# Column tiles for the short row tile, paired scores, and value products with the values as weights, in a two-layer streaming encoder

**Profiler page.** One profiled execution on the slowest core, in us unless ns is written; L12 is line 12 of the kernel. 1 busy time (PEld: TensorE's weight loads), 2 busy tenths in 40 slices (PEclk: granted clock), 3 DMA queues, 4 the chain that ended last, 5 costly groups with the idle time before them and its releaser, 6 DMA issues.

```text
span 1506.5 us, 31470 instructions
## 1 busy us (share of the span) xinstructions
PE 1349.0 (90%) x13871; PEld 921.2 (61%) x13871; DVE 466.6 (31%) x1125; ACT 281.8 (19%) x694; POOL 165.7 (11%) x216
## 2 busy tenths in 40 slices
PE   6999999996999999948999998989997899999970
PEld 3655445546888898924444454434554789988860
DVE  3047883223001000025345552234544101000006
ACT  2012332210000000012344431122311000000013
POOL 0033210001000000020111221110000100000004
PEclk9898889895999999978999998999987899999995
DMA  9300100008999999872000401011004999999944
GB/s 281 120 9 5 61 2 1 28 32 294 354 400 405 394 399 395 337 281 98 21 15 8 171 15 42 21 65 58 28 15 186 318 393 405 400 395 396 390 135 163
DMA packets 72920, 283.80 MB, mean 188 GB/s; under 512 B 19694, under 2 KB 23838, under 8 KB 64587
## 3 DMA queue, kind: packets, MB, share of 16 engines
q1 hardware_dynamic: 56190, 237.94, 41.2%
q0 software_dynamic: 9216, 31.11, 5.9%
q10 hardware_dynamic: 7372, 12.65, 2.4%
HBM read 257.20 MB, written 24.48 MB: 187 GB/s over the span
## 4 chain that ended last, share of the span: by engine, by line
PE 79%; DVE 8%; issue 7%; DMA 3%; POOL 2%; ACT 1%; ACTq 0%; POOLq 0%; SPq 0%; DVEq 0%
PE bank L1004 23%; PE bank L762 17%; PE bank L933 10%; PE bank L1018 6%; PE bank L1022 5%; PE bank L858 3%; PE bank L889 3%; PE bank L990 2%; PE bank L779 2%; PE bank L867 2%; DVE h L1781 1%; PE bank L942 1%; POOL slot L1920 1%; PE bank L769 1%; DVE xT L1418 1%
## 5 line engine op out<-in xcount | busy, mean ns | idle before, releaser
L1004 PE MATMUL bank<-arena,slot 128*64 128x96 f32 x8192 | 354.5, 248 | 9.7 <-issue 9.5
L1004 PEld LDWEIGHTS bank<-arena,slot 128*64 128x64 f32 x8192 | 344.8, 138 | 17.3 <-issue 14.1
L762 PE MATMUL bank<-slot,xT 128*128 128x512 f32 (+1 forms) x640 | 300.4, 626 | 0.9 <-issue 0.9
L762 PEld LDWEIGHTS bank<-slot,xT 128*128 128x128 f32 (+1 forms) x640 | 114.9, 184 | 160.5 <-issue 159.2
L1018 PE MATMUL bank<-slot,arena 128*32 128x384 f32 x1536 | 174.1, 488 | 2.2 <-ACT arena L1292 2.0
L1022 PE MATMUL bank<-slot,arena 128*32 128x128 f32 (+1 forms) x1024 | 174.0, 327 | 0.2 <-issue 0.2
L933 PE MATMUL bank<-slot,normed 128*128 128x512 f32 (+1 forms) x320 | 150.1, 626 | 0.9 <-ACT normed L1254 0.5
L1765 DVE TENSOR_TENSOR arena<-arena,bank 128x384 f32<-128x384 f32 x32 | 17.7, 554 | 358.6 <-ACT arena L1284 358.6
L1022 PEld LDWEIGHTS bank<-slot,arena 128*32 128x32 f32 x1024 | 108.9, 110 | 20.6 <-issue 1.9
L933 PEld LDWEIGHTS bank<-slot,normed 128*128 128x128 f32 (+1 forms) x320 | 57.9, 186 | 79.8 <-issue 78.7
L858 PE MATMUL bank<-arena 64*128 64x128 f32 (+4 forms) x240 | 85.6, 499 | 3.3 <-DVE stats L1529 1.6
(11 more groups left out here) (171 smaller groups left out, 1163.0 us busy)
## 6 DMA issues: line engine op xcount, KB each, us to landing
slot<-in_moe_w SPq DMA_DIRECT2D x96, 2048.0 KB, 17.5
slot<-in_w_in_odd SPq DMA_DIRECT2D x6, 2048.0 KB, 11.0
expert_rows<-arena ACTq DMA_DIRECT2D x32, 288.0 KB, 9.7
slot<-in_w_in_even SPq DMA_DIRECT2D x3, 2048.0 KB, 15.9
slot<-in_w_out_even SPq DMA_DIRECT2D x2, 2048.0 KB, 10.4
normed_rows<-slot POOLq DMA_DIRECT2D x8, 512.0 KB, 2.9
out<-arena POOLq DMA_DIRECT2D x16, 256.0 KB, 2.3
slot<-in_w_out_odd SPq DMA_DIRECT2D x2, 2048.0 KB, 8.6
```

The source lines that it names most:

```text
L762: last = nc.tensor.matmul(b[0:ROWS[t], 0:n], xT[:, k, tok(t)], w[:, k, 0:n], start=(k == 0), stop=(k == KC - 1))
L1004: last = nc.tensor.matmul(bank[c:c + P // 2, b, CAP * m:CAP * m + CAP], weights(w[par])[:, k, P * m + c:P * m + c + P // 2], xgT[:, par, k ...
```

**Timings so far.**

| what | value |
|---|---|
| time, median of 3 runs | 1511.06 us (1510.57 to 1515.34) |
| profiled execution: time, span | 1508.31 us, 1506.5 us |
| busy over the span | TensorE 1349.0 us (90%), VectorE 466.6 (31%), ScalarE 281.8 (19%), GpSimd 165.7 (11%) |
| chain that ended last | TensorE 79%, VectorE 8%, issue 7%, DMA 3% |
| 113 to 150 us, sparse attention | TensorE 35.18 us busy, VectorE 26.83, granted clock 0.82 |
| 150 to 188 us | TensorE 35.80, VectorE 31.82, clock 0.87 |
| 188 to 226 us | TensorE 34.58, VectorE 30.67, clock 0.82 |
| 300 to 650 us, experts of layer 0 | TensorE 329.24, DMA share 0.87, clock 0.95 |
| 760 to 800 us, stick-breaking attention | TensorE 38.24, VectorE 20.04, clock 1.00 |
| 1040 to 1080 us, differential attention | TensorE 40.00, VectorE 21.35, clock 1.00 |
| 1160 to 1440 us, experts of layer 1 | TensorE 267.14, DMA share 0.97, clock 0.97 |

**Reference program.**

```python
def dsa_attend(...):                      # layer 0
    ...
    sc = jnp.where(valid[:, :, None, None, :], sc, NEG_INF)
    p = jax.nn.softmax(sc, axis=-1)
    o = jnp.einsum('btgrk,btkgd->btgrd', p.astype(vs.dtype), vs)
...
def sb_attend(q, q_pos, *, k, v, k_pos):  # layer 1
    z = jnp.einsum('bthd,bshd->bhts', q, k).astype(jnp.float32) * dh ** -0.5
    causal = (k_pos[None, :] < q_pos[:, None])[None, None]
    lb = jnp.where(causal, jax.nn.log_sigmoid(-z), 0.0)
    suffix = lax.cumsum(lb, axis=3, reverse=True) - lb
    a = jnp.where(causal, jnp.exp(jax.nn.log_sigmoid(z) + suffix), 0.0)
    o = jnp.einsum('bhts,bshd->bthd', a.astype(v.dtype), v)
...
    y = jnp.concatenate([c_out, d_out], axis=-1) @ w_out
```

**Modification.** The 32-row tile's projections and output products of 512 columns are split into four products of 128 columns, which write to four 32-partition strips of the bank; their readers gather the four strips. The product u goes over 272 columns twice, sample tokens included. The scores of an even and an odd head are issued back to back. In the sparse and the stick-breaking attention the values become the weights and the turned probabilities the moving operand, an even head writing partitions 0 to 63 and an odd one 64 to 127 of the output, which is feature-major; the output transposes go, and ScalarE copies the output from PSUM into the mixed features. The sparse attention's division by the row sum moves to the probabilities: a reciprocal on VectorE and a product on GpSimd for each head ahead of the transpose. The ring of turned probabilities has four places in place of two for these two mechanisms.

```diff
+def tail_blocks(c, n):
+
+    return [(slice(DEC * (i // P), DEC * (i // P) + DEC), slice(i, i + P)) for i in range(c, c + n, P)]
...
+    if mech == "diff":
+        return [(t, hd, 0), (t, hd, 1)]
+    return [(t, hd, 0), (t, hd + 1, 0)] if hd % 2 == 0 else []
...
+        def probT_of(mech, n):
+
+            if mech in TILED and n % 4 >= 2:
+                return probT_more[:, n % 2]
+            return probT[:, n % 2]
...
                 for k in range(KC):
-                    last = nc.tensor.matmul(b[0:ROWS[t], 0:n], xT[:, k, tok(t)], w[:, k, 0:n],
-                                            start=(k == 0), stop=(k == KC - 1))
+                    if t == NT - 1 and n == 512:
+                        for part, cols in tail_blocks(0, n):
+                            last = nc.tensor.matmul(b[part, 0:P], xT[:, k, tok(t)], w[:, k, cols],
+                                                    start=(k == 0), stop=(k == KC - 1))
+                    else:
+                        last = nc.tensor.matmul(b[0:ROWS[t], 0:n], xT[:, k, tok(t)], w[:, k, 0:n],
+                                                start=(k == 0), stop=(k == KC - 1))
                 last.then_inc(bank_filled, 1)
...
-                        last = nc.tensor.matmul(b[:, :], weights(S_U)[:, k, P * f:P * f + P], xT[:, k, 0:SEQ],
-                                                start=(k == 0), stop=(k == KC - 1))
-                    last.then_inc(bank_filled, 1)
-                b = fill(("us",))
-                for f in range(4):
-                    for k in range(KC):
-                        last = nc.tensor.matmul(b[:, DEC * f:DEC * f + DEC],
-                                                weights(S_U)[:, k, P * f:P * f + P], xT[:, k, SEQ:NTOK],
-                                                start=(k == 0), stop=(k == KC - 1))
-                last.then_inc(bank_filled, 1)
+                    for i in range(2):
+                        b = fill(("u", f, i))
+                        xT_ready(0, 2 if i == 0 else NT - 1)
+                        for k in range(KC):
+                            last = nc.tensor.matmul(b[:, 0:HALF], weights(S_U)[:, k, P * f:P * f + P],
+                                                    xT[:, k, HALF * i:HALF * i + HALF],
+                                                    start=(k == 0), stop=(k == KC - 1))
...
-                    for c in range(2 if mech == "diff" else 1):
-                        b = fill((mech, "s", t, hd, c))
+                    both = [(hd, c, fill((mech, "s", t, hd, c))) for t, hd, c in scores_at(mech, g)]
+                    for hd, c, b in both:
...
+                    if mech not in TILED:
+                        values_of(mech, t, [hd])
+                    elif hd % 2 == 1:
+                        values_of(mech, t, [hd - 1, hd])
...
+                for hd in heads_:
+                    taken(pe, (mech, "pT", t, hd))
+                out = bank[:, NB + tile % 2, :]
+                for i, (vb, kr) in enumerate(blocks):
+                    for hd in heads_:
+                        pT = probT_of(mech, head_no(mech, t, hd))[0:kr, i, 0:r]
+                        first, last = i == 0, i == len(blocks) - 1
+                        if mech in TILED:
+                            c = HD * (hd // 4 if mech == "dsa" else hd)
+                            vals = vdsa if mech == "dsa" else vodd
+                            o, f = HD * (hd % 2), P * (hd // 2)
+                            ins = nc.tensor.matmul(out[o:o + HD, f:f + r], vals[0:kr, vb, c:c + HD], pT,
+                                                   start=first, stop=last)
                         else:
-                            taken(pe, (mech, "v", t))
-                        if t == NT - 1:
-                            pe.wait_ge(vrow_in, {"dsa": 32, "sb": 64, "diff": 96}[mech])
-                    taken(pe, (mech, "pT", t, hd))
-                    vals, w, c = {"dsa": (vdsa, HD, HD * (hd // 4)), "sb": (vodd, HD, HD * hd),
-                                  "diff": (vodd, P, P * hd)}[mech]
-                    out = bank[:, NB + tile % 2, :]
-                    for i, (vb, kr) in enumerate(blocks):
-                        last = nc.tensor.matmul(out[0:r, w * hd:w * hd + w], probT[0:kr, n % 2, i, 0:r],
-                                                vals[0:kr, vb, c:c + w], start=(i == 0),
-                                                stop=(i == len(blocks) - 1))
-                    last.then_inc(out_filled, 1)
+                            ins = nc.tensor.matmul(out[0:r, P * hd:P * hd + P], pT,
+                                                   vodd[0:kr, vb, P * hd:P * hd + P], start=first, stop=last)
+                        if last:
+                            ins.then_inc(out_filled, 1)
...
+                    w = weights(slots[k // 4], 4)[:, k % 4, 512 * j:512 * j + 512]
+                    if t == NT - 1:
+                        for part, cols in tail_blocks(0, 512):
+                            last = nc.tensor.matmul(b[part, 0:P], mixT[:, k, tok(t)], w[:, cols],
+                                                    start=(k == 0), stop=(k == KC - 1))
+                    else:
+                        last = nc.tensor.matmul(b[0:ROWS[t], :], mixT[:, k, tok(t)], w,
+                                                start=(k == 0), stop=(k == KC - 1))
...
+                ring = 4 if mech in TILED else 2
+                if n >= ring:
+                    act.wait_ge(out_filled, n + 1 - ring)
+                pT = probT_of(mech, n)
...
-                                             accum_out=rowsum[0:r, n % 16:n % 16 + 1]).then_inc(prob_ready, 1)
+                                             accum_out=rowsum[0:r, n % 16:n % 16 + 1]).then_inc(sel_exp, 1)
...
-                    read(nc.scalar.copy(mixT[:, f:f + 4, tok(t)], src))
+                    tile = tiles_before[mech] + t
+                    act.wait_ge(out_filled, head_no(mech, t, HEADS[mech] - 1) + 1)
+                    src = bank[:, NB + tile % 2, :].rearrange("p (f n) -> p f n", f=4)[:, :, 0:r]
+                    nc.scalar.copy(mixT[:, f:f + 4, tok(t)], src).then_inc(mix_written, 1)
...
+            def inverse_of(t, hd):
+
+                r, n = ROWS[t], head_no("dsa", t, hd)
+                dve.wait_ge(sel_exp, n + 1)
+                nc.vector.reciprocal(rinv[0:r, n % 16:n % 16 + 1], rowsum[0:r, n % 16:n % 16 + 1])\
+                  .then_inc(inverse, 1)
+
             def step_A(mech, g):
                 count = HEADS[mech]
                 if g < NT * count:
                     t, hd = divmod(g, count)
                     scores_of(mech, t, hd)
-                    if mech == "dsa" and t + 1 < NT:
-                        select_rounds(t + 1, 2 * hd, 2 * hd + 2)
+                if mech == "dsa" and 0 <= g - 1 < NT * count:
+                    inverse_of(*divmod(g - 1, count))
+                if g < NT * count and mech == "dsa" and t + 1 < NT:
+                    select_rounds(t + 1, 2 * hd, 2 * hd + 2)
...
-                if mech == "dsa":
-                    c = 8 * (t % 2)
-                    link(nc.vector.reciprocal(rinv[0:r, c:c + 8], rowsum[0:r, c:c + 8]))
-                    tt(o.rearrange("p (h d) -> p h d", h=8), out.rearrange("p (h d) -> p h d", h=8),
-                       rinv[0:r, c:c + 8].unsqueeze(2).broadcast_to([r, 8, HD]), ALU.mult)\
-                      .then_inc(out_read, 1)
-                elif mech == "sb":
-                    nc.vector.tensor_copy(o, out).then_inc(out_read, 1)
...
+            def scaled(t, hd):
+
+                r, nk, n = ROWS[t], keys_at(t)[1], head_no("dsa", t, hd)
+                pool.wait_ge(inverse, n + 1)
+                p = prob_of("dsa", n)[0:r, 0:nk]
+                nc.gpsimd.tensor_scalar(p, p, rinv[0:r, n % 16:n % 16 + 1], None, ALU.mult).then_inc(prob_ready, 1)
+
             def step_A(mech, g):
+                if mech == "dsa" and 0 <= g - 1 < 8 * NT:
+                    scaled(*divmod(g - 1, 8))
...
```

More of the change, by code:

```diff
@@ L19 @@
 NTOK = SEQ + DEC
+HALF = NTOK // 2
 NKEY = SEQ + PAST + DEC
@@ L73, with scores_at, scores_of_step @@
 LN_EXP_SET = 6
+TILED = ("dsa", "sb")
 LAG = {"dsa": 2, "sb": 3, "diff": 2}
+def scores_at(mech, g):
+    t, hd = divmod(g, HEADS[mech])
+    if mech == "diff":
+        return [(t, hd, 0), (t, hd, 1)]
+    return [(t, hd, 0), (t, hd + 1, 0)] if hd % 2 == 0 else []
+def scores_of_step(mech, g):
+    t, hd = divmod(g, HEADS[mech])
+    return [(t, hd, c) for c in range(2 if mech == "diff" else 1)]
 def schedule():
@@ L198, in schedule, with bank_plan @@
     return placed
-def bank_plan(steps):
+def bank_plan(steps, scores_at):
     plan = []
@@ L207, in bank_plan @@
         elif kind == "u":
-            plan += [(("u", f), "act") for f in range(4)]
-            plan += [((x,), "act") for x in ("us", "hist", "pool_p", "pool_s")]
+            plan += [(("u", f, i), "act") for f in range(4) for i in range(2)]
```

(128 more changed lines are left out.)

45 lines of the change are left out of this document (16 added, 29 removed).

**After the run.** New time over old: 0.9599, so faster.

The changed kernel takes 1450.86 us (median of 4 runs, 1449.02 to 1452.85); the ratio to the kernel before is 0.9599, 95% interval 0.9574 to 0.9624. That is a gain of 60 us where 105 were forecast, and 5 us above the top of the range.

The account below looks back on a forecast made before the run. TensorE was taken as the limit in the attention stretches outside the experts. Five savings summed to 131 us, less 25 us for VectorE and latency, about 105 us gained: 1406 us predicted, between 1378 and 1446.

Parts of the forecast that it names:

- The TensorE sum: In the attention stretches outside the two expert stretches: five removals of TensorE time, together 131 us.
- the 32-row tail: Projections and output products of the 32-row tile, 90 us in all, become four 128-column tiles each, saving about 55 us.
- The paired scores: Attention scores: issued in pairs, eighty at 0.34 us less each save 27 us.
- The value products: Attention values as weights, a pair 0.23 us against 0.62: 31 us for 80 pairs, some 6 us for the tail tile.
- The halves of u: Product u: its separate sample columns cost 9.3 us, of which some 7 us go.
- The output transposes: Attention output: 40 transposes go, some 5 us.
- 25 us of its saving: Sparse attention: given back to VectorE's selection load with a reciprocal per head, and to latency of GpSimd's scaling in the chain.
- The alternative that the forecast named: Scaling chain and paired fills stall TensorE 3.3 us per sparse head, only 49 us saved: 1594 us; slower had chance 0.02.

**Why the prediction was right in its sum and wrong in what reaches the end.**

The change was forecast to take 131 us of TensorE work away, to lose 25 us of that to waits, and to bring 1406 us in a range of 1378 to 1446. It came to 1450.86 us, a ratio of 0.9599 (0.9574 to 0.9624): the direction was right, the size was not.

**The main cause.** In the sparse attention the division by the row sums moved ahead of the transpose, one reciprocal on VectorE and one product on GpSimd for each head, and TensorE then waited for it, 39.4 us in 18 waits by the profile. From the first sparse score to the last value product TensorE's busy time fell from 205.5 to 170.5 us, yet the stretch grew from 212.9 to 220.4 us. With the division left out that stretch took 194.1 us and the kernel 1426.82 us; with the sparse value products alone put back as they had been, 202.4 us and 1429.71 us. So the part of the change that concerns the sparse attention's values made the kernel about 20 us slower, and the other parts carry the gain. With the whole division moved to ScalarE the kernel took 1430.55 us: even then the new value products there are no gain over the old ones.

**The TensorE sum.** It was close: 117.9 us measured for 131 forecast. The terms below are busy times of single groups of products, which overlap at their borders, and so add up to more than TensorE's busy time fell, to 133 us. Term by term: the 32-row tail, forecast 55 us, gave 63 (60.0 and 27.8 us of projections and output products became 17.3 and 7.4). The Trainium skill, "TensorEngine Tiling (Array Packing)", section "Theoretical Speedup", gives up to 4x for a small dimension of at most 32; the trace agrees, with 0.94 us of a 512-column product becoming 0.27, 3.5 times. The paired scores, forecast 27 us, gave 32 (85.6 to 53.7). That this came near is in part luck: the forecast had set unpaired scores of several widths, 0.92 us each, beside paired ones of 384 columns alone, 0.58. The value products, forecast 37 us, gave 26: they were priced at the experts' pace, but a pair here takes 29.1 / 80 = 0.36 us and not 0.23. The halves of u, forecast 7 us, took 31.9 us where 29.3 + 9.3 had stood, 6.7 less. The output transposes, forecast 5 us, gave 5.

The pairs' price shows in their groups, in the timeline of the changed kernel from 125 to 305 us (start, time; a pair is four records):

```profile
185.46 0.66 PE L936 MATMUL bank<-slot,arena 128*64 128x128 f32 x8
...
194.61 1.54 PE L936 MATMUL bank<-slot,arena 128*64 128x128 f32 x12
...
228.36 0.88 PE L936 MATMUL bank<-slot,arena 128*64 128x128 f32 x12
239.74 1.09 PE L936 MATMUL bank<-slot,arena 128*64 128x128 f32 x16
```

Two, three and four pairs at a granted clock of 1.00 take 0.66, 0.88 and 1.09 us: a pair more costs 0.22 us, as priced, but each group costs some 0.2 us besides, and there are 32 of them. The group at 194.61 us ran at 0.50, the lower level, and took 1.54 us.

**What fails to reach the end.** This is the step that failed: the forecast took TensorE for the limit of the attention and gave back only 25 us of its saving, to VectorE's load and to latency; the trace shows 117.9 - 57.4 = 60.5 us. Of them 42.5 us are new idle time in the sparse stretch (7.4 to 49.9), where the whole of TensorE's saving was lost. The forecast had seen VectorE busy for 89 of 113 us and had named the new chain, but it set them against the average, and did not follow one head. One head shows it: its exponents end at 207 us, its reciprocal waits on VectorE for selection rounds, indexer steps and the next head's scores until 214.80, GpSimd adds 1.24 us, and the transpose starts at 216.45. The alternative that the forecast named, 3.3 us of stall on each of 40 sparse heads, had the right chain at three times its size: 42.5 us are 1.1 us a head, and the profile shows 18 waits of the transposes, 39.4 us in all, not one for each head.

**Which part of the chain.** With the reciprocal alone moved to ScalarE the sparse stretch fell by 10.5 us, to 209.9, and the transposes still waited 25.0 us for GpSimd; the kernel's 1442.91 us is not clearly apart from the changed kernel's 1450.86, as their intervals overlap. With the product moved there too the stretch fell to 199.3 us and the kernel took 1430.55 us, with nothing left out. So both engines count: 10.5 us of length for the first move and 10.6 for the second. GpSimd's product waits in order behind the pooling's window sums and is slow itself; those two were not told apart.

**The second limit.** Leaving out the division took 21.2 us of the 42.5 us of new idle time away (49.9 to 28.7); the rest stayed, for the most part as waits for VectorE's masked scores. There VectorE's selection costs time: with half of its rounds left out as well the stretch fell from 194.1 to 178.0 us and the kernel from 1426.82 to 1409.47 us. The sum should have compared TensorE's remaining work with VectorE's where most of the selection falls, before it counted a gain there. In that part of the sparse stretch TensorE's busy time went from 112.4 to 89.4 us, and VectorE's, 96.5 us before, is 98.6: by the work alone VectorE becomes the busier of the two. Over the whole sparse stretch it does not show (170.5 against 130.0 us).

**The clock.** From 170 to 217 us the granted clock of TensorE was 0.73 of full speed, a mean between its levels of 1.2 and 2.4 GHz, with TensorE busy for 28.2 of 47.1 us; in about the same work before it was 0.89, with 45.0 of 48.4 us busy. Without the division the clock of the sparse stretch went from 0.85 to 0.90, and TensorE's busy time from 170.5 to 165.4 us for the same products, so that 5.1 of the 26.3 us that the stretch lost are busy time. That idle time alone sets the clock is not shown: in the kernel before it was 0.89 from 266 to 311 us with TensorE busy throughout.

**Layer 1.** Its two attentions went from 415.3 to 376.7 us while TensorE's busy time there fell by 55.8 us, 391.0 to 335.2; idle time grew by 17.2 us. By TensorE's waits before and after, the new ones are for the last exponents of the stick-breaking attention (1.7 and 10.0 us), for VectorE's masking of its scores (5.2 and 8.9) and for ScalarE's copies of projections out of PSUM (3.2 and 9.5); the wait for VectorE's combination of the two maps was there before (8.8 and 8.6). The first and the last of these, before and after (total, times, longest):

```profile
PE bank L867 <- DVE slot L1565: 8.8, 7, 2.2
...
PE bank L867 <- ACT slot L1237: 1.7, 2, 1.2
```
```profile
PE bank L905 <- ACT slot L1300: 10.0, 7, 2.3
PE bank L905 <- DVE slot L1656: 8.6, 7, 2.1
```

Which change brings them was not tried. Before the first sparse score 10.3 us were gained, and from each attention to its experts 5.8 and 7.0.

**What to carry to other kernels.**

When work moves from behind a product to in front of it, follow one item through the engines' orders, and count what stands ahead of it on each; a step of 0.16 us placed behind 8 us of in-order work and waits is 8 us of latency, whatever the engine's mean load. When the bound engine is relieved by a sixth, sum the next engine's work in that same stretch, since its waits were hidden before. A gain of one form is best priced from rows of the same form and run length: the experts' long trains of 64-column tiles with 96 moving columns ran at 43 ns a record (half a product), by estimate 0.23 us for a pair with 128 columns; the groups of 4 to 16 records here came to 0.36 us a pair.

**What the runs showed of the hardware.**

GpSimd's product of a tile with one scalar for each partition is slow: ScalarE's copy with such a scale does the same in 0.40 of the time at 512 columns and 0.52 at 128. The groups by form, first GpSimd in the changed kernel, then ScalarE in the kernel with the whole division there:

```profile
L2005 POOL TENSOR_SCALAR slot<-slot,stats 128x512 f32<-128x512 f32 x8 | 12.5, 1567 | 28.1 <-DVE stats L1618 28.1
...
L2005 POOL TENSOR_SCALAR slot<-slot,stats 128x128 f32<-128x128 f32 x8 | 4.8, 602 | 19.8 <-DVE stats L1618 19.8
```
```profile
L1289 ACT ACTIVATE slot<-slot 128x512 f32<-128x512 f32 x8 | 5.1, 633 | 1.6 <-DVE slot L1607 1.6
...
L1289 ACT ACTIVATE slot<-slot 128x128 f32<-128x128 f32 x8 | 2.5, 312 | 3.0 <-DVE slot L1607 3.0
```

From 128 to 512 columns GpSimd adds (1567 - 602) / 384 = 2.5 ns a column, ScalarE (633 - 312) / 384 = 0.84. The Trainium skill, "GPSIMD Engine Reference", section "Engine selection", sets GpSimd beside VectorE and calls its one-input operations roughly line-rate. The measurement decides: here a column costs GpSimd three times what it costs ScalarE, and VectorE's one-input operation on 128x512 (two constants in place of a scalar for each partition) took 0.43 us in the changed kernel, against GpSimd's 1.57.
